# Bias rows loaded whole, first scores ahead of the last projection tile, and residual products ended by token half

**Trace summary.** How to read it: one execution, slowest core, us unless ns; L and a number is a source line. 1 busy time by engine, 2 the same in 40 slices (tenths; PEclk the granted TensorE clock), 3 DMA queues, 4 the chain that set the end, 5 groups by cost and what they waited for, 6 DMA issues and landing times.

```text
span 2858.5 us, 46060 instructions
## 1 busy us (share of the span) xinstructions
PE 2645.6 (93%) x19758; PEld 2416.8 (85%) x19758; DVE 1496.8 (52%) x2075; ACT 1301.3 (46%) x1793; POOL 443.0 (15%) x539
## 2 busy tenths in 40 slices
PE   6789997999999899999999868999999899999999
PEld 4579886898897799998898858979898798889897
DVE  2454455544555544835544975445545544835544
ACT  3443345433456543444533555444555533444533
POOL 0021110211105321304120001200000121304120
PEclk7889999999999999999999989999999999999999
DMA  7446643466448355434455404554243355435453
GB/s 294 162 175 252 242 162 108 188 235 237 147 149 113 103 196 205 172 125 171 162 190 199 148 10 157 196 176 177 104 145 122 111 192 200 173 121 184 162 192 140
DMA packets 67961, 478.82 MB, mean 168 GB/s; under 512 B 7920, under 2 KB 8112, under 8 KB 11440
## 3 DMA queue, kind: packets, MB, share of 16 engines
q1 hardware_dynamic: 63936, 464.85, 44.6%
q0 software_dynamic: 3824, 11.05, 2.7%
HBM read 474.79 MB, written 1.08 MB: 166 GB/s over the span
## 4 chain that ended last, share of the span: by engine, by line
PE 81%; DVE 8%; DMA 4%; ACT 3%; issue 2%; POOL 2%; SPq 0%; DVEq 0%; ACTq 0%; POOLq 0%
PE ps L953 19%; PE ps L621 12%; PE ps L622 12%; PE ps L623 12%; PE ps L651 5%; PE ps L653 5%; PE ps L652 5%; DVE cv L1794 3%; DMA bias_raw<-rel_bias_dram 2%; DMA w_raw<-weights_dram 2%; PE ps L869 1%; PE ps L891 1%; PE ps L699 1%; PE ps L661 1%; PE ps L855 1%
## 5 line engine op out<-in xcount | busy, mean ns | idle before, releaser
L1425 DVE TENSOR_TENSOR w_lo<-w_raw,w_hi 128x2048 fp32r<-128x2048 f32 x389 | 895.9, 2305 | 729.8 <-ACT w_hi L1098 729.2
L1098 ACT ACTIVATE w_hi<-w_raw 128x2048 fp32r<-128x2048 f32 x389 | 744.5, 1914 | 453.6 <-PE ps L953 340.8
L621 PE MATMUL ps<-H_hi,w_hi 128*128 128x256 f32 x3168 | 890.8, 281 | 18.0 <-POOL H_lo L1902 11.9
L622 PE MATMUL ps<-H_lo,w_hi 128*128 128x256 f32 x3168 | 883.6, 279 | 0.0
L623 PE MATMUL ps<-H_hi,w_lo 128*128 128x256 f32 x3168 | 883.3, 279 | 0.0
L621 PEld LDWEIGHTS ps<-H_hi,w_hi 128*128 128x128 f32 x3168 | 600.8, 190 | 32.7 <-issue 19.0
L623 PEld LDWEIGHTS ps<-H_hi,w_lo 128*128 128x128 f32 x3168 | 601.7, 190 | 0.0
L622 PEld LDWEIGHTS ps<-H_lo,w_hi 128*128 128x128 f32 x3168 | 600.4, 190 | 0.0
L651 PE MATMUL ps<-w_hi,H_hi 128*128 128x256 f32 x1248 | 355.4, 285 | 6.2 <-POOL H_lo L1902 4.1
L652 PE MATMUL ps<-w_lo,H_hi 128*128 128x256 f32 x1248 | 350.4, 281 | 0.0
L653 PE MATMUL ps<-w_hi,H_lo 128*128 128x256 f32 x1248 | 350.2, 281 | 0.0
(11 more groups left out here) (219 smaller groups left out, 2778.8 us busy)
## 6 DMA issues: line engine op xcount, KB each, us to landing
w_raw<-weights_dram SPq DMA_DIRECT2D x437, 1024.0 KB, 4.8
Y<-rows_in_dram POOLq DMA_DIRECT2D x9, 512.0 KB, 4.3
gate_row<-gate_rows POOLq DMA_DIRECT2D x6, 512.0 KB, 4.8
bias_raw<-rel_bias_dram POOLq DMA_DIRECT2D x32, 96.0 KB, 5.8
consts<-consts_in_dram SPq DMA_DIRECT2D x1, 2880.0 KB, 13.6
Y<-ctx_in_dram SPq DMA_DIRECT2D x1, 1024.0 KB, 10.3
X<-x_in_dram SPq DMA_DIRECT2D x1, 1024.0 KB, 8.2
out_dram<-X SPq DMA_DIRECT2D x2, 512.0 KB, 2.7
```

The costliest lines, as they stand in the source:

```text
L621: mm(out, whi[:, cols], hi, start=first, stop=False, skip_group_check=True)
L622: mm(out, whi[:, cols], lo, start=False, stop=False, skip_group_check=True)
L1098: return nc.scalar.activation(*a, **k)
L1425: V.tensor_tensor(w_lo[:, slot, :], w_raw[:, slot, :], whole(w_hi)[:, slot, :], ALU.subtract).then_inc(lo_done, 1)
```

**Starting point.**

- time, median of 3 runs: 2862.26 us (2859.0 to 2865.9)
- profiled execution, its own time: 2860.63 us
- its span: 2858.5 us
- TensorE matmul busy: 2645.6 us, 93%
- VectorE busy: 1496.8 us, 52%
- ScalarE busy: 1301.3 us, 46%
- GpSimd busy: 443.0 us, 15%
- chain that ended last: TensorE 81%, VectorE 8%, DMA 4%, ScalarE 3%
- of it, bias_raw<-rel_bias_dram: 2%
- bias loads: 32 of 96 KB

**Reference program.**

```python
def one_row(r):
    ...
    dr_idx = r0 + jnp.arange(kh, dtype=jnp.int32) - r + NA_KH - 1
    bias = rel_bias[:, dr_idx[None, :, None], dc_idx[:, None, :]]
    bias = bias.reshape(H, GRID_W, n).astype(jnp.float32)
    s_nb = jnp.einsum('bqhd,bjhd->bhqj', q_row, k_rows).astype(jnp.float32) * scale + bias[None]
    s_nb = jnp.where(mask[None, None], s_nb, NEG)
    s_cx = jnp.einsum('bqhd,bjhd->bhqj', q_row, k_ctx).astype(jnp.float32) * scale
    p = jax.nn.softmax(jnp.concatenate([s_nb, s_cx], axis=-1), axis=-1).astype(v.dtype)
```

```python
x = x + _rmsnorm(m, norm_w[i, 1])
f = _swiglu_2(_rmsnorm(x, norm_w[i, 2]), ffn_w_in[i], ffn_w_out[i])
x = x + _rmsnorm(f, norm_w[i, 3])
```

**Patch.** Three things. (1) The bias of a head is loaded as one contiguous row of 374 values per partition, not as six rows of 64; the six windows are cut when GpSimd adds the mask. The buffers lie in `Y`, and the first two heads are loaded before the wait for the keys. (2) In front of the last projection tile of the neighbourhood attention and of both dilated halves, TensorE does the first pair's scores, and VectorE and ScalarE their maxima and exponents. PSUM banks follow the ring. (3) The last two tiles of every `gemm_b` are done quarter by quarter, token half 0 first; the rounding of the second weight tile behind it goes from ScalarE to GpSimd.

```diff
-        free[:] = [0, 1, 2, 3]
...
-        bias_raw = [over("bias_raw0", 54, [P, 6 * GW]), over("bias_raw1", 68, [P, 6 * GW])]
+        bias_raw = [Y[:, i, 0:BIAS_W] for i in range(2)]
...
+        def attend_behind(ph):
+
+            after = plan[plan.index(ph) + 1]
+            return after if after["kind"] == "attend" and after["which"] != "ev" else None
+
+        def qkv_bank(ph, j):
+
+            return pair(ph, 3 if attend_behind(ph) and j == len(ph["tiles"]) - 1 else j % 3)
+
+        def bank_of(ph, k):
+
+            return 2 * ph["ring"][k // 2] + k % 2
+
+        def score_bank(ph, u):
+            if ph["which"] == "od":
+                return bank_of(ph, u % 4)
+            return bank_of(ph, 4 if ph["which"] == "dil" and u == 1 else 2 * (u % 2))
...
+        split_by_pool = [ph["at"]["t"] + ph["chunks"] // 2 + 1 for ph in plan if ph["kind"] == "gemm_b"]
...
+            def scores(ph, i):
+                u0, which = ph["at"]["u"], ph["which"]
+                free_of = 2 if which == "od" else 1
+                if i >= free_of:
+                    pe.wait_ge(s_max, u0 + 2 * (i - free_of) + 2)
+                both = [operands(ph, 2 * i), operands(ph, 2 * i + 1)]
+                parts = len(both[0])
+                for g in range(parts):
+                    for e in range(2):
+                        q, k = both[e][g]
+                        last = mm(ps[:, score_bank(ph, 2 * i + e) + g // 2, (g % 2) * T:(g % 2) * T + T], q, k,
+                                  start=True, stop=True)
+                        if g == parts - 1:
+                            last.then_inc(s_done, 1)
...
-                    bank = pair(ph, j % 3)
+                    bank = qkv_bank(ph, j)
                     slot_read(ph, j)
                     if j == 1 and behind_attend:
                         pe.wait_ge(o_lo, ph["at"]["pu"])
+                    if bank != pair(ph, j % 3):
+                        ahead = attend_behind(ph)
+                        pe.wait_ge(q_evac, ahead["at"]["q"])
+                        pe.wait_ge(v_evac, RING + ahead["at"]["ea"] - 2)
+                        scores(ahead, 0)
...
 
                 def turn_p(u):
                     pe.wait_ge(p_exp, u0 + u + 1)
+                    if u == 0:
+                        pe.wait_ge(s_max, u0 + 2)
...
 
-                    bank = 6 + i % 2
+                    bank = bank_of(ph, 6 + i % 2)
+                    if i == 0:
+                        pe.wait_ge(v_evac, RING + ph["at"]["ea"])
...
-                    if i < n // 2:
-                        scores(i)
+                    if i < n // 2 and (i or which == "ev"):
+                        scores(ph, i)
...
-                    if o < n - 1:
+                    if o < n - 2:
                         for kk in range(2):
                             for b in range(2):
                                 for parts in ((0, 1), (2,)):
@@ -968,11 +998,15 @@
                         before = plan[plan.index(ph) - 1]
                         if o == 0 and gates_of(before):
                             turn_gates(before)
-                        continue
-                    for b, h in HALVES:
+                for b, h in HALVES:
+                    for o in (n - 2, n - 1):
+                        slot = (at["t"] + o) % RING
                         for kk in range(2):
-                            ins = product(slot, 2 * o + kk, kk, b, h, (0, 1, 2), False, kk == 1)
-                        ins.then_inc(tile_done if (b, h) == (1, 1) else b_done, 1)
+                            ins = product(slot, 2 * o + kk, kk, b, h, (0, 1, 2), False, o == n - 1 and kk == 1)
+                        if (b, h) == (1, 1):
+                            ins.then_inc(tile_done, 1)
+                        elif o == n - 1:
+                            ins.then_inc(b_done, 1)
...
-                if tile >= NT or tiles[tile][0] == "ada":
+                if tile >= NT or tiles[tile][0] == "ada" or tile in split_by_pool:
                     return
                 slot = tile % RING
+                if tile - 1 in split_by_pool:
+                    act.wait_ge(hi_done, tiles[tile][2])
                 act.wait_ge(loaded[slot], (tile // RING + 1) * 16)
                 act.wait_ge(tile_done, tile - 1)
                 A(w_hi[:, slot, :], w_raw[:, slot, :], ACT.Copy).then_inc(hi_done, 1)
...
+                    bank = qkv_bank(ph, j)
+                    if bank != pair(ph, j % 3):
+                        exponents(attend_behind(ph), 0)
+                        exponents(attend_behind(ph), 1)
...
+                    bank = qkv_bank(ph, j)
+                    if bank != pair(ph, j % 3):
+                        maximum(attend_behind(ph), 0)
+                        maximum(attend_behind(ph), 1)
                     split(ph, 0, j)
...
+                    norm_rows(ph)
+                tile = at["t"] + ph["chunks"] // 2 + 1
+                if tile < NT and tiles[tile][0] == "gemm":
+                    slot = tile % RING
+                    pool.wait_ge(loaded[slot], (tile // RING + 1) * 16)
+                    pool.wait_ge(tile_done, tile - 1)
+                    pool.wait_ge(hi_done, tiles[tile][2])
+                    G.tensor_copy(w_hi[:, slot, :], w_raw[:, slot, :]).then_inc(hi_done, 1)
...
-                step = 2 * NA_KW - 1
-                pool.wait_ge(q_evac, ph["at"]["q"])
-                pool.wait_ge(consts_loaded, 16)
-
                 for h in range(NA_H + 1):
                     if h < NA_H:
                         if h >= 2:
                             pool.wait_ge(b_masked, h - 1)
                         for half in range(2):
-                            first = (h * (2 * NA_KH - 1) + 5 - half) * step + NA_KW - GW
-                            src = bass.AP(rel_bias.tensor, first, [[1, GW], [step, 6], [1, GW]])
-                            G.dma_start(bias_raw[h % 2][half * GW:half * GW + GW].rearrange(
-                                "p (d k) -> p d k", k=GW), src).then_inc(b_loaded[h % 2], 16)
+                            first = (h * (2 * NA_KH - 1) + 5 - half) * BIAS_STEP + NA_KW - GW
+                            src = bass.AP(rel_bias.tensor, first, [[1, GW], [1, BIAS_W]])
+                            G.dma_start(bias_raw[h % 2][half * GW:half * GW + GW],
+                                        src).then_inc(b_loaded[h % 2], 16)
+                    if h == 1:
+                        pool.wait_ge(q_evac, ph["at"]["q"])
+                        pool.wait_ge(consts_loaded, 16)
                     if h >= 1:
                         g = h - 1
                         pool.wait_ge(b_loaded[g % 2], 32 * (g // 2 + 1))
                         if g >= 4:
                             pool.wait_ge(s_max, ph["at"]["u"] + 4 * ((g - 4) // 2) + 3 + g % 2)
                         m = con("na_mask").rearrange("p (o k) -> p o k", o=1).broadcast_to([P, 6, GW])
-                        raw = bias_raw[g % 2][:].rearrange("p (d k) -> p d k", k=GW)
+                        raw = bias_raw[g % 2]
+                        windows = bass.AP(raw.tensor, raw.offset + GW - 1, [raw.ap[0], [BIAS_STEP, 6], [-1, GW]])
                         G.tensor_tensor(bias[:, g % 4].rearrange("p (d k) -> p d k", k=GW),
-                                        raw[:, :, ::-1], m, ALU.add).then_inc(b_masked, 1)
+                                        windows, m, ALU.add).then_inc(b_masked, 1)
```

More of the change, by code:

```diff
@@ L32 @@
 NA_H, NA_KH, NA_KW, GW = 16, 8, 16, 64
+BIAS_STEP = 2 * NA_KW - 1
+BIAS_W = 5 * BIAS_STEP + GW
 EPS, LN_EPS, NEG = 1e-6, 1e-5, -1e30
@@ L271, in unit @@
     return 2 * (u // 4) + u % 2, u // 2 % 2
-def score_bank(which, u):
-    return 2 * (u % 2) + (u // 2 % 2 if which == "od" else 0)
 def two_blocks_kernel(nc, weights, x_in, ctx_in, params_in, consts_in, rows_in, rel_bias, out):
@@ L754, in turn, with operands @@
                 last.then_inc(q_turned, 1)
+            def operands(ph, u):
+                which, lat = ph["which"], ph["who"] == "lat"
+                h, b = unit(u)
+                rows = slice(64 * (h % 2), 64 * (h % 2) + 64)
+                tok = slice(b * P, b * P + P)
+                if which == "ev":
+                    ks = [ev_k[rows, h // 4, :], ev_kc[rows, h // 4, :]] if lat else [ev_kc[rows, h // 4, :]]
+                    return [(qT[rows, h // 2, tok], k) for k in ks]
+                if which == "od":
+                    return [(qT[rows, h // 2, tok], k[rows, h // 2, :]) for k in (kT, kcT)]
+                return [(dq[rows, 4 * g + h // 2, tok], dk[rows, 4 * g + h // 2, :]) for g in range(3)]
+            def scores(ph, i):
[12 more added lines that the diff above has]
+                            last.then_inc(s_done, 1)
             def qkv(ph):
@@ L828, in attend @@
                 pe.wait_ge(q_evac, ph["at"]["q"])
-                pe.wait_ge(v_evac, RING + ph["at"]["ea"])
                 if which == "ev":
+                    pe.wait_ge(v_evac, RING + ph["at"]["ea"])
```

(100 more changed lines are left out.)

**Effect.** The kernel now needs 1.0% less time.

The changed kernel took 2834.48 us, median of 4 runs (2818.83 to 2837.7), beside 2860.63 us (2856.11 to 2865.9) for the kernel before. The two medians are 26 us apart. The ratio taken over all runs is 0.9895, 95% interval 0.9864 to 0.9927, which is 30 us faster, 21 to 39 us. The prediction was 2828 us, 2812 to 2846. The profiled execution took 2831.94 us, its span 2829.8 us.

The account below looks back on a forecast made before the run. TensorE was taken to bound the kernel (93% busy). Gains of 11.5 + 5 + 16 + 4 = 36 us, of which 34 were kept because a covered wait often uncovers the next, gave 2828 us, range 2812 to 2846 us.

Parts of the forecast that it names:

- 11.5 us for the bias loads: Neighbourhood attention: with contiguous rows and two heads fetched ahead, bias loads drop out of the chain, 15 x 0.77 = 11.5 us.
- 5 us for the early scores: Start of three attentions: first scores ahead of the last projection tile cover idle TensorE, about 2 us each, 5 in all.
- 16 + 4 us for the ends of the residual products: End of fourteen residual products: eight norms about 2 us each, 16 us; six gated perhaps 0.7 us each, 4 us.
- 15 steps of 4.25 - 3.48 us: Neighbourhood attention: each pair of units goes from 4.25 us, paced by bias loads, to 3.48 us, over 15 steps.
- GpSimd's share: Neighbourhood attention: GpSimd, issuing and adding biases at nearly the same pace, may keep some of the 11.5 us.
- a stall of 2.38 us behind the first maxima: Start of three attentions: TensorE sits idle 2.38 us behind the first maxima, covered by the early first scores.
- 1 us for the last keys: Two dilated halves: TensorE must now wait for the last keys to be copied, put at 1 us.
- the step that failed: End of residual products: all fourteen gain, eight norms about 2 us each and six gated perhaps 0.7 us each.
- eight times 2 us for those that are normed: Behind eight residual products: ScalarE squares the last quarter about 2.0 us late; about 2 us gained each, 16 us.
- six times 0.7 for those that are gated: Behind six gated residual products: a shorter queue, perhaps 0.7 us gained each, 4 us.
- Finishing token half 0 a tile earlier: End of residual products: token half 0 finished 2.7 us earlier, helping leave only the last quarter's chain behind the product.
- The way to the other side: Behind thirteen norms: slow GpSimd copies delay the second tile 4 us or more, costing 52 us, ending at about 2878 us.

**Why the prediction was right in sum and wrong in one term.**

The prediction gave 2828 us, 2812 to 2846, for the measured 2834.48. It summed three terms: 11.5 us for the bias loads, 5 us for the early scores, and 16 + 4 us for the ends of the residual products. That makes 36.5, written as 36, of which it kept 34.

**The main cause.** The neighbourhood attention was paced by its bias loads, and they are fast now. From the last but one projection tile to the first product behind the attention the kernel before took 80.92 us (82.41 in a second trace), the changed one 68.09. Without the early scores it took 70.19, so 10.7 us (12.2 by the second trace) are the bias and 2.1 the early scores. The prediction had 11.5 us for the bias, as 15 steps of 4.25 - 3.48 us. The pace of 3.48 us, read where TensorE had not waited, became the pace of nearly the whole attention. The 4.25 us came from one pair of loads and was a little high: the 15 steps from the first pair's turn to the last one's took 59.66 us before, 3.98 each, and 49.69 after. Of the 12.8 us the steps gave 10.0; 1.2 us came behind the last turn and 1.6 in front of the first.

**What made the loads fast.** One long row per partition lands in 2.7 us, six rows of 64 land in 5.8 us. The row holds 219 values, not the 374 named with the change: five steps of 31 and a window of 64, 876 B, and 64 such rows are the 54.8 KB of the page. With the six rows put back but still issued early, into the new buffers, a load took 5.9 us and the attention 4.64 us longer; the loads set the pace once the four heads masked ahead were used up. With the long rows issued as late as before it took no longer at all (68.10 against 68.09). The DMA queue's lines over the attention, 860 to 950 us (packets, MB, share of 16 engines' time), first of the kernel before, then of the changed kernel with the rows issued late, which has all 32 loads in that window too and one gate row of 0.52 MB besides:

```profile
q0 software_dynamic: 1536, 3.15, 59.9%
```

```profile
q0 software_dynamic: 1168, 2.32, 13.9%
```

The bytes fell by a quarter (those of the bias loads alone by 43%) and the engines' time by three quarters, so the bytes alone don't explain the engines' time. The landing, 53% shorter for 43% fewer bytes, doesn't tell pieces from bytes. That it is the number of pieces fits, but the two were changed together in every run, and pieces were not varied alone. The Trainium skill, in "DMA: Bandwidth & Descriptors", section Specifications, asks for at least 512 B in a transfer for full rate; the six rows were of 256 B each, the one is of 876 B, and the traces agree with it (5.8 us against 2.7).

**GpSimd's share.** The prediction feared that GpSimd, issuing and masking at nearly the same pace, would keep some of the gain. It kept none that shows: a load costs it 528 ns to issue in place of 656, and it waits for VectorE to free a buffer (14.5 us in all), where VectorE had waited 19.7 us for the masked bias.

**The early scores.** The prediction had 5 us in three places, by covering a stall of 2.38 us behind the first maxima and paying 1 us for the last keys. The stretches gave 2.1 us in the neighbourhood attention (from the run without early scores) and 2.4 and 3.3 us in the dilated halves, 7.8 in all. The stall for the keys is 0.85 us, and a start-up gap of 0.73 us, which the prediction left out, went too: TensorE's idle time in a dilated half fell from 5.99 to 3.73 us, by 2.26. The rest is its clock, which the prediction left out as well. The rows give, of the kernel before, the attention of the first half, that of the second, and 3 us of the second right behind its 2.38 us stall: the stretch and its length, busy us (and instructions) of TensorE, weight loads, VectorE, ScalarE and GpSimd, then granted clock, DMA share and GB/s.

```profile
2039.55:2073.13 33.58, 30.20 (x309) 23.95 (x310) 18.73 (x64) 24.48 (x44) 1.82 (x4) 1.00 0.08 30
```

```profile
2187.81:2223.01 35.20, 31.83 (x309) 25.02 (x310) 18.80 (x64) 23.27 (x43) 1.83 (x4) 0.95 0.08 30
```

```profile
2192.00:2195.00 3.00, 3.00 (x14) 2.03 (x15) 0.29 (x1) 0.77 (x2) 0.00 (x0) 0.50 0.00 0
```

Behind the same stall the granted clock fell to 0.50, the level of 1.2 GHz, in the second half and not in the first, and the second half took 1.62 us longer. Without the early scores it fell in both halves (0.72 over the 6 us behind each stall), which is why undoing them cost 3.5 and 3.1 us there; in the changed kernel it was 1.00 in both. Why the first half of the kernel before was spared isn't shown.

**The residual products, the step that failed.** The prediction gave all fourteen a gain, eight times 2 us for those that are normed and six times 0.7 for those that are gated, 20 us. Measured in the turn gap, TensorE's idle time between the product and the first turned chunk of the norm behind it: six times 1.95 us (5.57 before, 3.62 after) and once 0.33, 12 us. With the third part undone the six gaps were 5.57 us again. The 2 us for one normed product was right, read as the lateness of ScalarE's square of the last quarter behind the product's end: 2.00 us before, 0.03 after, and in each kernel the turn gap is this lateness plus 3.56 to 3.59 us. The step that failed is counting it where no lateness had been shown. Behind a gated product ScalarE doesn't square PSUM at all, and VectorE was already there when the last quarter ended. VectorE's timeline of the kernel before, gating the last quarter and then scaling the second token half:

```profile
970.96 0.69 DVE L1714 TENSOR_TENSOR gated<-ps,gate_row 128x512 f32<-128x512 f32 x1
...
973.74 0.88 DVE L1517 TENSOR_SCALAR xs<-X,x_stat 128x512 f32<-128x512 f32 x2
```

and of the changed kernel, the same two:

```profile
965.59 0.69 DVE L1770 TENSOR_TENSOR gated<-ps,gate_row 128x512 f32<-128x512 f32 x1 [1.33 <-PE ps L983]
...
968.37 0.88 DVE L1564 TENSOR_SCALAR xs<-X,x_stat 128x512 f32<-128x512 f32 x2
```

In both kernels these two rows are 2.78 us apart, and the first begins 0.04 us behind the product. The only difference is that VectorE now idles 1.33 us for the last quarter: the work of the other quarters was done earlier, and nobody waited for it. In the second gated product alone VectorE began 0.37 us behind the product before and 0.04 us after, which is the 0.33 us. Behind the convolution the gap is 7.1 us in both kernels: there VectorE first adds a bias to the last quarter, and it starts 0.04 us behind the product in both. Behind the very last product there is no next tile to round: 6.1 us to the end in both.

A shorter gap isn't wholly time won either, for the granted clock was 0.50 right behind these gaps in every kernel looked at (1577.5 to 1584.0 us before, 1564.1 to 1567.3 after the change). From the end of the product to the start of the 48th projection product behind it the six places together took 92.5 and 91.5 us in the two traces of the kernel before and 92.7 with the third part undone, but 80.2 to 85.2 us in four traces of kernels that have the whole third part. So over whole stretches this term gave between 6 and 12.5 us, by the trace.

**Which half of the third part did it.** With the rounding on GpSimd and the old order of tiles the gap was 3.92 us; with both 3.62; with neither 5.57. The order of tiles alone was not run. Moving the rounding gives 1.65 of the 1.95 us. Finishing token half 0 a tile earlier, which the prediction named first, gives 0.3.

**The way to the other side.** The prediction feared that GpSimd would copy the 128x2048 tile too slowly, making the second tile late by 4 us or more. The thirteen copies took 1.89 to 2.37 us, beside 1.91 us on ScalarE, and TensorE's waits for a low part rose only from 0.5 to 2.6 us in the whole kernel. The Trainium skill ("GPSIMD Engine Reference", section 4.1 Engine selection) calls GpSimd roughly line-rate for operations of one input; the trace agrees.

**The sum.** The terms measured are 10.7 + 7.8 + 12.0 = 30.5 us, where 36 were summed and 34 kept. The medians gave 26 us, the ratio 30, TensorE's idle time in the two traces 26.2, and the interval, 21 to 39 us, holds them all. That the forecast came as near as it did is in part luck: 8 us too many for the residual products stand beside 3 too few for the early scores, and the 2 us held back were for uncovered waits that no trace shows. Runs of kernels that differ in nothing near some stretch still differ there by several us: the fourth residual product started anywhere from 675.7 to 684.3 us over eight traces. The medians of the kernels with one part undone (2831.5 to 2844.0 us) have intervals that overlap, so their order proves little; what is shown here is shown by the stretches.

**What to carry to other kernels.**

When one engine's late arrival is the gain, measure that lateness at every place counted (here: start of the last quarter's first consumer minus end of the product), and count zero where it is already zero. Finishing an early half sooner gives little where the last part's own chain ends the wait (0.3 us here). Look at the granted clock behind a stall too: removing the stall can give back more than its own length (1.62 us more for 2.38 here), or less. And where a small load sits on the chain, look at its bytes and at the length of its contiguous pieces before fetching it earlier: a stock fetched ahead runs out, a faster load doesn't.

**What the runs showed of the hardware.**

TensorE has two steps for the same stream of products. A projection tile of 48 products of 256 columns takes 5.44 us in some tiles and 5.65 us in others, at a granted clock of 1.00 in both. Among the first fifty tiles or so the two alternate; behind them TensorE keeps one step for many tiles, and most changes (56 of 71 over eight traces) come with a stall of over 0.3 us in the tile or the one ahead of it. The windows of before (1411 to 1496 us) and of the changed kernel (1402 to 1487 us), the same phase, with busy us (and instructions) of TensorE, weight loads, VectorE, ScalarE and GpSimd, then granted clock, DMA share and GB/s:

```profile
1411.00:1496.00 85.00, 85.00 (x724) 85.00 (x724) 40.72 (x30) 32.80 (x30) 17.06 (x30) 1.00 0.52 186
```

```profile
1402.00:1487.00 85.00, 85.00 (x752) 85.00 (x751) 41.87 (x32) 35.09 (x32) 18.24 (x32) 1.00 0.55 197
```

752 products against 724 in 85 us, 3.9% more. Over eight traces 71 to 130 of the 276 tiles went at the slow step (a mean step between neighbouring products over 115.5 ns), and 59 tiles x 0.21 us = 12 us. The four runs of the changed kernel spread over 19 us; that the step makes part of this spread is an estimate, for only one of them has a trace. What picks the step was not found.

The loads' engine time was the other surprise: going from six pieces of 256 B to one of 876 B cut the DMA queue's share of the engines' time in the stretch from 59.9% to 13.9%, while the load's landing only halved, from 5.8 to 2.7 us.
